# Indices of the expert gathers: copied unit by unit by GpSimd from a two-block buffer, in place of being read straight from a one-block buffer

## Chip, cores and metric

The kernel runs on one core of one Trainium2 chip. The metric is device time in microseconds (us) of one execution.

## What is computed

One decoder layer runs over 1024 prompt tokens and 8 sample tokens: an RWKV-7 mixer beside a gated MLP, then PEER, then a gated embedding and a final norm. The change touches PEER alone. PEER picks, for each token, 8 heads x 16 = 128 experts out of 16,384, each of them one row of 1024 floats in `U` and one in `V`:

```python
def block(args):                       # 128 tokens at a time
    x_b, e_b, g_b = args               # tokens, their 128 expert indices, their 128 gates
    u_rows = jnp.take(U, e_b, axis=0)
    act = jax.nn.gelu(jnp.einsum('tkd,td->tk', u_rows, x_b).astype(jnp.float32), approximate=False) * g_b
    v_rows = jnp.take(V, e_b, axis=0)
    return jnp.einsum('tk,tkd->td', act.astype(v_rows.dtype), v_rows)
```

The indices come from a top-16 over two halves of 128 keys and a second top-16 over their 256 sums; `eidx = first * 128 + second`.

## The kernel before

The tokens go in blocks of 128, one token per partition. Iteration `i` of the main loop does three things at once: `front(i)`, all of the layer up to the choice of experts for block `i`; the experts (PEER) of block `i - 1`; and `tail(i)`, what follows PEER, for block `i - 2`. Iteration 0 has no experts, iterations 1 to 8 have them (2 to 7 are a hardware loop, so `i` is a register there), and two short ones finish.

The 128 experts of a block are 32 units (`UNITS`) of 4 (`UNIT`). For each expert, GpSimd (POOL) issues two indirect DMAs of 128 rows x 4 KB = 512 KB: `gather_u` into one of 8 slots of `uring` (L687) and `gather_v` into one of 8 slots of `vring` (L697). `gather_u(i, n, j)` waits until the row that used its slot has been multiplied (`u_used`); `gather_v(i, n, j)` waits until VectorE or TensorE has added up expert `j` of unit `n - 2` (`vve_used`, `vpe_used`). The issue order on POOL is: four u gathers of unit 0, and then for every unit `n` and `j = 0..3` the u gather of unit `n + 1` and the v gather of unit `n`. An issue of a gather reads one column of the index tile `eidx` (128 partitions x 128 columns, one column per expert).

VectorE (DVE) takes each u row times the tokens (`tensor_tensor_reduce`, L1696: CUSTOM_DVE_ANT_0, in the profile), ScalarE (ACT) the gelu of a unit, DVE the gates (L1677). The v rows are added up by DVE (L1689) or, as diagonal matrices built by ACT, by TensorE (L1017): 1 to 4 experts of a unit go to TensorE (`PE_SHARE`). Between the experts every engine's program holds the stages of `front` and `tail`, in an order written out by hand and spread over the 128 experts by weights (`drive`, `STAGE_WEIGHTS`, `SPREAD`): after each expert so many stages as are due. The order on an engine is fixed when the program is built. SyncE (SP) streams the dense weights through 4 slots of `wbuf`.

`eidx` is written by DVE in two halves of 64 columns (`choose`, L1512). The first half for block `i` is written in the last stage of `front(i)`, "expert", while the experts of block `i - 1` still run; since these read the same tile, DVE first waits there until TensorE has added up unit 15 of them (`vpe_used`, L1511). The second half is written by `late(i - 1)` early in the next iteration. POOL waits for `topk_done` at the start of a block and for `late_done` before it gathers for unit 16.

`settle(eng)` is a semaphore increment that stands behind waits on register values. `link(ins)` makes an engine wait for its own instruction.

Of the kernel before, what the change touches and what calls it, by code (L numbers as in the profile page):

```python
# [28 lines left out]
U32 = mybir.dt.uint32  # L29
# [5 lines left out]
P = 128  # L35
# [12 lines left out]
HK = H * TOPK  # L48
# [2 lines left out]
SLOTS = 4  # L51
LEVELS = 6
NU, NV = 8, 8
UNIT = 4
UNITS = HK // UNIT
SPREAD = 123
# [8 lines left out]
def pe_experts(n):  # L65

    share = PE_SHARE[max(start for start in PE_SHARE if start <= n)]
    return {1: (2,), 2: (0, 2), 3: (0, 1, 2), 4: (0, 1, 2, 3)}[share]


def ve_experts(n):

    return tuple(j for j in range(UNIT) if j not in pe_experts(n))

# [3 lines left out]

def summed(who, i, n, j=UNIT - 1):

    if n < 0:
        i, n = i - 1, n + UNITS
    return (i - 1) * PER_BLOCK[who] + sum(len(who(m)) for m in range(n)) + sum(e <= j for e in who(n))
# [108 lines left out]
def build(nc, a, outs):  # L192
# [5 lines left out]
    peer_u, peer_v = a["peer_u"][0], a["peer_v"][0]  # L198
# [8 lines left out]
    with ctx:  # L207
        sb = lambda name, shape, dt=F32: ctx.enter_context(nc.sbuf_tensor(name, shape, dt))
        sems = {}

        def sig(name):

            if name not in sems:
                sems[name] = ctx.enter_context(nc.semaphore(name))
            return sems[name]
# [29 lines left out]
        wbuf = sb("wbuf", [P, SLOTS, 2 * WC])  # L245
        uring = sb("uring", [P, NU, D])
        vring = sb("vring", [P, NV, D])

        x = sb("x", [P, D])
        xT = sb("xT", [P, KT, P])  # L250
# [19 lines left out]
        e1 = sb("e1", [P, HK])  # L270
        e2 = sb("e2", [P, HK])
        gate = sb("gate", [P, HK])
        eidx = sb("eidx", [P, HK], U32)

        px = sb("px", [P, D])
        pgate = sb("pgate", [P, HK])
# [1 line left out]
        accv = sb("accv", [P, D])  # L278
        ph = sb("ph", [P, 2, UNIT])
        pg = sb("pg", [P, 2, UNIT])  # L280
        pact = sb("pact", [P, 2, UNIT])
        sdg = sb("sdg", [P, NS, NS])
# [28 lines left out]
        def settle(eng):  # L311

            eng.sem_inc(sig("settled_" + eng_name[id(eng)]), 1)
# [13 lines left out]
        def wait_pos(eng, s, v):  # L327
            if not isinstance(v, int) or v > 0:
                eng.wait_ge(s, v)
# [303 lines left out]
        @block.gpsimd  # L633
        def _(gp):
            eng_name[id(gp)] = "gp"
            steps = [0]

            def link(ins):
                steps[0] += 1
                ins.then_inc(sig("gp_step"), 1)  # L640
                gp.wait_ge(sig("gp_step"), steps[0])

            def select(out, pattern, base, mult, op=ALU.is_ge, fill=0.0):
                link(gp.affine_select(out=out, in_=out, compare_op=op, fill=fill, base=base, pattern=pattern, channel_multiplier=mult))

            link(gp.memset(xm[0:1, :], 0.0))
            gp.sem_inc(sig("zero_row"), 1)
            link(gp.memset(ident[:, :], 0.0))
            select(ident[:, :], [[-1, P]], 0, 1, ALU.not_equal, 1.0)
            link(gp.memset(m_back[:, :], 0.0))  # L650
            select(m_back[:, :], [[-1, P]], 0, 1, ALU.not_equal, -1.0)
            select(m_back[:, :], [[-1, P]], 1, 1, ALU.not_equal, 1.0)
            link(gp.memset(diag8[:, :, :], 0.0))
            select(diag8[:, :, :], [[1, NS], [-1, NS]], 0, 0, ALU.not_equal, 1.0)
            for m, off in ((m_causal, 0), (m_incl, 0), (m_strict, -1)):
                link(gp.memset(m[:, :], 1.0))
                select(m[:, :], [[1, P]], off, -1)
                if m is not m_causal:
                    select(m[:, CH:P], [[0, CH]], -CH, 1)
            link(gp.memset(chunk_of[:, :], 1.0))  # L660
            select(chunk_of[:, 0:1], [[0, 1]], CH - 1, -1)
            select(chunk_of[:, 1:2], [[0, 1]], -CH, 1)
            link(gp.memset(m_level[:, :, :], 0.0))
            for m in range(LEVELS):
                w = 1 << m
                up = m_level[:, m, :].rearrange("p (b u w) -> p b u w", u=2, w=w)[:, :, 1, :]
                nb = P // (2 * w)
                link(gp.memset(up, 1.0))
                select(up, [[-2 * w, nb], [0, w]], 0, 1)
                select(up, [[2 * w, nb], [0, w]], w - 1, -1)  # L670
            link(gp.memset(m_pairT[:, :], 1.0))
            select(m_pairT[:, :].rearrange("p (b u) -> p b u", u=2)[:, :, 1], [[0, CH]], -1, 0)
            select(m_pairT[:, :], [[-1, P]], -1, 1, ALU.is_equal)
            link(gp.iota(iota_i[:, :], pattern=[[1, TOPK]], base=0, channel_multiplier=0))
            for k, value in enumerate((RMS_EPS, LN_EPS, GN_EPS)):
                link(gp.memset(eps[:, k:k + 1], value))
            gp.sem_inc(sig("consts_ready"), 1)

            def expert_rows(n, j):

                return bass.IndirectOffsetOnAxis(ap=eidx[:, n * UNIT + j:n * UNIT + j + 1], axis=0)

            def gather_u(i, n, j):
                s = n % 2 * UNIT + j
                wait_pos(gp, sig("u_used"), (i - 1) * HK + n * UNIT + j - NU + 1)
                settle(gp)
                gp.indirect_dma_start(uring[:, s, :], None, peer_u, expert_rows(n, j)).then_inc(sig(f"u{s}_full"), 16)  # L687

            def gather_v(i, n, j):
                s = n % 2 * UNIT + j  # L690
                if not isinstance(i, int) or i > 1 or n >= 2:
                    if j in pe_experts((n - 2) % UNITS):
                        gp.wait_ge(sig("vpe_used"), summed(pe_experts, i, n - 2, j))
                    else:
                        gp.wait_ge(sig("vve_used"), summed(ve_experts, i, n - 2, j))
                    settle(gp)
                gp.indirect_dma_start(vring[:, s, :], None, peer_v, expert_rows(n, j)).then_inc(sig(f"v{s}_full"), 16)  # L697

            def expert(i, n, j):

                if n == 0 and j == 0:
                    gp.wait_ge(sig("topk_done"), i)
                    settle(gp)
                    for jj in range(UNIT):
                        gather_u(i, 0, jj)
                if n + 1 < UNITS:
                    if j == 0 and n + 1 == UNITS // 2:
                        gp.wait_ge(sig("late_done"), i)
                        settle(gp)
                    gather_u(i, n + 1, j)  # L710
                gather_v(i, n, j)

            def peer_sample():
                gp.wait_ge(sig("handed"), NB + 1)
                for t in range(NS):
                    gp.indirect_dma_start(uring[:, t, :], None, peer_u, bass.IndirectOffsetOnAxis(ap=sidx[:, t:t + 1], axis=0)).then_inc(sig(f"u{t}_full"), 16)
                for t in range(NS):
                    gp.wait_ge(sig("sxt_used"), t + 1)
                    gp.indirect_dma_start(vring[:, t, :], None, peer_v, bass.IndirectOffsetOnAxis(ap=sidx[:, t:t + 1], axis=0)).then_inc(sig(f"v{t}_full"), 16)

            def nothing(i):
                return
                yield

            drive(nothing, nothing, nothing, expert, lambda i: None, lambda i: None, peer_sample, gp)


# [537 lines left out]
        def _(ve):  # L1265
            eng_name[id(ve)] = "ve"
            steps = [0]
            v = nc.vector

            def link(ins):  # L1270

                steps[0] += 1
                ins.then_inc(sig("ve_step"), 1)
                ve.wait_ge(sig("ve_step"), steps[0])
# [56 lines left out]
            def front(i):  # L1331
# [126 lines left out]
                ve.sem_inc(sig("x_norm_done"), 1)  # L1458

                yield from choose(i, n, 0, "")  # L1460
                if not prompt:
                    yield from choose(i, n, 1, "Z")
# [5 lines left out]
            def choose(i, n, part, mark):  # L1468
# [3 lines left out]
                mine = slice(HH * TOPK * part, HH * TOPK * (part + 1))  # L1472
# [33 lines left out]
                    link(v.tensor_reduce(dst, one.rearrange("p (j k) -> p j k", k=TOPK), AX.X, ALU.add))  # L1506
                yield f"{mark}expert"
                link(stt(e1[0:n, mine], e1[0:n, mine], float(NK), e2[0:n, mine], ALU.mult, ALU.add))
                if n == P:
                    if part == 0 and (not isinstance(i, int) or i > 0):  # L1510
                        ve.wait_ge(sig("vpe_used"), summed(pe_experts, i, UNITS // 2 - 1))  # L1511
                    link(v.tensor_copy(eidx[:, mine], e1[:, mine]))  # L1512
                ve.wait_ge(sig("cv_exp"), 2 * i + part + 1)
                link(v.tensor_reduce(st[0:n, 48:48 + HH], c3(gate_h), AX.X, ALU.add))
                link(v.reciprocal(st[0:n, 48:48 + HH], st[0:n, 48:48 + HH]))
# [3 lines left out]
            def late(i):  # L1519

                yield from choose(i, P, 1, "L")
                ve.sem_inc(sig("late_done"), 1)
# [229 lines left out]
```

## Time and profile before

| | |
|---|---|
| time, median of 3 runs | 4227.41 us (4218.86 to 4229.37) |
| profiled execution, its own time | 4227.41 us |
| its span, first to last instruction | 4225.7 us |
| granted TensorE clock, mean | 0.866 |
| PE, DVE, POOL, ACT busy | 73%, 73%, 57%, 21% |
| HBM read | 1386.84 MB, mean 331 GB/s with what is written |

Busy time is that of instructions; a DMA issued by POOL counts on POOL for the time that its issue takes, and its data move later. "Idle before" is the time in which the engine stood ahead of an instruction, with what ended it; "issue" means that nothing in the profile was waited for. The blocks with experts begin at about 278, 722, 1199, 1680, 2162, 2640, 3117 and 3586 us.

### The profile page before, as it was taken

How to read it: one execution, taken by the hardware profiler on the slowest of the kernel's cores; microseconds unless marked ns; L12 is line 12 of the kernel's file. 1: busy time of each engine (PE TensorE's matmuls, PEld its weight loads, DVE VectorE, ACT ScalarE, POOL GpSimd, SP SyncE). 2: the span in 40 equal slices, each digit the busy share in tenths (PEclk: the TensorE clock that was granted, in tenths of full speed). 3: DMA queues.
4: the chain of work that ended last, by engine and by line, in shares of the span. 5: the costliest groups of instructions: out<-in, count | busy, mean ns of one | idle time of the engine just before them, and what ended most of it. 6: DMA issues, size and time to landing. Idle time of an engine off the chain costs nothing.

```text
span 4225.7 us, 43665 instructions
## 1 busy us (share of the span) xinstructions
PE 3074.1 (73%) x11794; PEld 1728.8 (41%) x11794; DVE 3068.8 (73%) x6161; ACT 867.3 (21%) x1753; POOL 2393.8 (57%) x2113
## 2 busy tenths in 40 slices
PE   6846787678776778768776787768776787763766
PEld 3742455236532455235432454325442455211431
DVE  2467886879577876868577886779578886778582
ACT  2111211221131212221121211222121212220112
POOL 1016766567556765558556674657556674565541
PEclk8878899879988899979998799889988899876778
DMA  4169899989999899989999799989999899998975
GB/s 157 45 230 383 321 368 393 385 307 355 380 359 370 302 369 351 381 307 349 365 358 395 267 371 374 373 320 351 368 354 396 298 365 378 352 334 300 355 261 203
DMA packets 453900, 1399.88 MB, mean 331 GB/s; under 512 B 44129, under 2 KB 55681, under 8 KB 453650
## 3 DMA queue, kind: packets, MB, share of 16 engines
q0 software_dynamic: 297216, 1082.26, 68.2%
q1 hardware_dynamic: 156434, 314.66, 20.5%
q8 instruction: 110, 1.80, 0.2%
q14 instruction: 140, 1.15, 0.1%
HBM read 1386.84 MB, written 9.93 MB: 331 GB/s over the span
## 4 chain that ended last, share of the span: by engine, by line
PE 33%; DVE 31%; DMA 20%; issue 10%; ACT 4%; PEld 1%; POOL 1%; DVEq 0%; SPq 0%; ACTq 0%; POOLq 0%; PEldq 0%
PE peer_acc L1017 11%; DMA wbuf<-in_w_in_dram 9%; DVE uring L1696 7%; PE bank L776 5%; DMA wbuf<-in_peer_wq_dram 4%; DMA wbuf<-in_w_out_dram 3%; DVE accv L1689 3%; PE bank L879 2%; PE bank L932 2%; DMA vring<-in_peer_v_dram,eidx 2%; PE bank L930 1%; DVE feat L1528 1%; PE bank L737 1%; PE bank L994 1%; PE bank L934 1%
## 5 line engine op out<-in xcount | busy, mean ns | idle before, releaser
L697 POOL DMA_INDIRECT vring<-in_peer_v_dram,eidx x1024 | 1208.9, 1181 | 950.4 <-PE peer_acc L1017 574.2
L687 POOL DMA_INDIRECT uring<-in_peer_u_dram,eidx x1024 | 1154.7, 1128 | 782.8 <-issue 549.5
L1017 PE MATMUL peer_acc<-vring,dg 128*128 128x512 f32 x2368 | 1274.5, 684 | 412.5 <-ACT dg L1065 405.6
L1696 DVE CUSTOM_DVE_ANT_0 uring<-uring,px 128x1024 f32<-128x1024 f32 x1024 | 1239.3, 1220 | 141.8 <-DMA uring<-in_peer_u_dram,eidx 54.9
L1017 PEld LDWEIGHTS peer_acc<-vring,dg 128*128 128x128 f32 x2368 | 488.9, 218 | 1032.8 <-issue 682.9
L776 PE MATMUL bank<-wbuf,xT 128*128 128x512 f32 (+3 forms) x1440 | 688.5, 626 | 258.8 <-DMA wbuf<-in_w_in_dram 175.1
L1689 DVE SCALAR_TENSOR_TENSOR accv<-vring,pact,accv 128x1024 f32<-128x1024 f32 x424 | 545.0, 1285 | 52.6 <-DMA vring<-in_peer_v_dram,eidx 37.2
L776 PEld LDWEIGHTS bank<-wbuf,xT 128*128 128x128 f32 (+1 forms) x1440 | 271.5, 197 | 668.2 <-issue 294.9
L879 PE MATMUL bank<-xT,wbuf 128*128 128x128 f32 (+1 forms) x2304 | 292.9, 284 | 51.5 <-DMA wbuf<-in_peer_wq_dram 48.8
L879 PEld LDWEIGHTS bank<-xT,wbuf 128*128 128x128 f32 x2304 | 285.0, 204 | 76.2 <-DMA wbuf<-in_peer_wq_dram 61.1
L1065 ACT ACTIVATE dg<-ident,pact 128x128 f32<-128x128 f32 x592 | 201.2, 393 | 560.1 <-DVE pact L1677 556.1
L1065 ACT ACT_TABLE_LOAD x212 | 272.0, 1283 | 20.0 <-DMA z<-in_x_prompt_dram 13.7
L1065 ACT ACTIVATE pg<-ph 128x4 f32<-128x4 f32 x257 | 52.7, 205 | 819.9 <-DVE ph L1696 802.5
L737 PE MATMUL bank<-ident,z 128*128 128x128 f32 (+1 forms) x288 | 51.3, 336 | 191.6 <-ACT z L1065 106.1
L1526 DVE MAX8 sv<-feat 128x8 f32<-128x128 f32 (+1 forms) x144 | 41.7, 289 | 144.3 <-ACT feat L1065 139.4
L737 PEld LDWEIGHTS bank<-ident,z 128*128 128x128 f32 (+1 forms) x288 | 41.9, 182 | 220.2 <-issue 220.2
L1448 DVE TENSOR_TENSOR x<-bank,x 128x512 f32<-128x512 f32 (+1 forms) x18 | 12.4, 690 | 142.5 <-PE bank L776 142.5
L1355 DVE TENSOR_TENSOR xm<-bank,feat 128x512 f32<-128x512 f32 (+1 forms) x32 | 20.0, 624 | 122.1 <-PE bank L815 122.1
L1677 DVE TENSOR_TENSOR pact<-pg,pgate 128x4 f32<-128x4 f32 x256 | 40.3, 158 | 88.9 <-ACT pg L1065 88.9
L1065 ACT ACTIVATE xm<-bank 128x512 f32<-128x512 f32 (+1 forms) x36 | 19.9, 553 | 407.4 <-PE bank L879 407.4
L1065 ACT ACTIVATE uv<-bank 128x512 f32<-128x512 f32 (+4 forms) x61 | 31.4, 528 | 293.6 <-PE bank L776 240.7
L1696 DVE DVE_READ_ACCUMULATOR2_ANT ph<- 128x1 f32 x1024 | 82.2, 80 | 0.0
(285 smaller groups left out, 3297.3 us busy)
## 6 DMA issues: line engine op xcount, KB each, us to landing
wbuf<-in_w_in_dram SPq DMA_DIRECT2D x198, 512.0 KB, 10.8
wbuf<-in_peer_wq_dram SPq DMA_DIRECT2D x144, 512.0 KB, 9.0
wbuf<-in_w_out_dram SPq DMA_DIRECT2D x72, 512.0 KB, 11.1
wbuf<-in_ple_gate_w_dram SPq DMA_DIRECT2D x72, 512.0 KB, 6.9
uring<-in_peer_u_dram,eidx POOLq DMA_INDIRECT x1024, 7.6
vring<-in_peer_v_dram,eidx POOLq DMA_INDIRECT x1024, 7.7
wbuf<-in_ple_w_dram SPq DMA_DIRECT2D x18, 512.0 KB, 8.0
feat<-in_shift_mu_dram SPq DMA_DIRECT2D x9, 896.0 KB, 14.4
```

Source lines behind the costliest of these rows:

```text
L687: gp.indirect_dma_start(uring[:, s, :], None, peer_u, expert_rows(n, j)).then_inc(sig(f"u{s}_full"), 16)
L697: gp.indirect_dma_start(vring[:, s, :], None, peer_v, expert_rows(n, j)).then_inc(sig(f"v{s}_full"), 16)
L737: return nc.tensor.transpose(out, in_, ident[0:n, 0:n])
L776: last = mm(b[0:n, 0:width(name)], xT[:, k, 0:n], w[:, j, :], start=(k == 0), stop=(k == KT - 1))
L879: last = mm(b[:, c * P:c * P + n], w[:, j, c * P:(c + 1) * P], xT[:, k, 0:n], start=(k == 0 and c == 0), stop=(k == KT - 1 and c == 3))
L930: heads4(i, f"X{g}{m}", lambda b, h, hh: mm(hd(b, h), hd(CT[g], h), hd(TIg, h), start=True, stop=True), g)
L932: heads4(i, f"TXt{g}{m}", lambda b, h, hh: mm(hd(b, h), hd(XXg, h), hd(TTg, h), start=True, stop=True), g)
L934: heads4(i, f"TX{g}{m}", lambda b, h, hh: mm(hd(b, h), hd(TTg, h), hd(XXg, h), start=True, stop=True), g)
L1017: last = mm(acc[c][:, :], dg[:, n % 2, at, :], vring[:, s, c * 512:(c + 1) * 512], start=(n + at == 0), stop=(n == UNITS - 1 and j == pe_e ...
L1065: return nc.scalar.activation(out, in_, f, **kw)
L1689: ins = stt(accv[:, :], vring[:, s, :], act_j, accv[:, :], ALU.mult, ALU.add)
L1696: v.tensor_tensor_reduce(out=uring[:, s, :], in0=uring[:, s, :], in1=px[:, :], scale=1.0, scalar=0.0, op0=ALU.mult, op1=ALU.add, accum_out ...
```

## The change

`eidx` becomes two blocks wide (256 columns); block `i` uses columns `(i % 2) * 128` on. DVE's two writes of indices go to that half, also for the 8 sample tokens, and DVE's wait for `vpe_used` ahead of the first is gone. On POOL a new tile `idx_c` (128 partitions x 4 units x 4 columns) holds the indices of 4 units. Ahead of the first u gather of each unit, POOL copies that unit's 4 columns from `eidx` into `idx_c` (`copy_idx`), waits for its own copy, and then issues gathers that read `idx_c`. Ahead of the copy it waits until the unit that used this slot of `idx_c`, 4 units back, has been multiplied and added up (three waits on values that are registers in the loop).

```diff
+NI = 4
...
+        idx_c = sb("idx_c", [P, NI, UNIT], U32)
...
-        eidx = sb("eidx", [P, HK], U32)
+        eidx = sb("eidx", [P, 2 * HK], U32)
...
-            def expert_rows(n, j):
-
-                return bass.IndirectOffsetOnAxis(ap=eidx[:, n * UNIT + j:n * UNIT + j + 1], axis=0)
+            def copy_idx(i, n):
+
+                g = (i - 1) * UNITS + n
+                if not isinstance(i, int) or i > 1 or n >= NI:
+
+                    gp.wait_ge(sig("u_used"), (g - NI + 1) * UNIT)
+                    gp.wait_ge(sig("vpe_used"), summed(pe_experts, i, n - NI))
+                    settle(gp)
+                    gp.wait_ge(sig("vve_used"), summed(ve_experts, i, n - NI))
+                    settle(gp)
+                at = ((i - 1) % 2) * HK + n * UNIT
+                src = eidx[:, at:at + UNIT] if isinstance(i, int) else eidx[:, bass.ds(at, UNIT)]
+                gp.tensor_copy(idx_c[:, n % NI, :], src).then_inc(sig("idx_copied"), 1)
+                gp.wait_ge(sig("idx_copied"), g + 1)
+                settle(gp)

             def gather_u(i, n, j):
                 s = n % 2 * UNIT + j
                 wait_pos(gp, sig("u_used"), (i - 1) * HK + n * UNIT + j - NU + 1)
                 settle(gp)
-                gp.indirect_dma_start(uring[:, s, :], None, peer_u, expert_rows(n, j)).then_inc(sig(f"u{s}_full"), 16)
+                gp.indirect_dma_start(uring[:, s, :], None, peer_u, bass.IndirectOffsetOnAxis(ap=idx_c[:, n % NI, j:j + 1], axis=0)).then_inc(sig(f"u{s}_full"), 16)
...
-                gp.indirect_dma_start(vring[:, s, :], None, peer_v, expert_rows(n, j)).then_inc(sig(f"v{s}_full"), 16)
+                gp.indirect_dma_start(vring[:, s, :], None, peer_v, bass.IndirectOffsetOnAxis(ap=idx_c[:, n % NI, j:j + 1], axis=0)).then_inc(sig(f"v{s}_full"), 16)

             def expert(i, n, j):

                 if n == 0 and j == 0:
                     gp.wait_ge(sig("topk_done"), i)
                     settle(gp)
+                    copy_idx(i, 0)
                     for jj in range(UNIT):
                         gather_u(i, 0, jj)
                 if n + 1 < UNITS:
-                    if j == 0 and n + 1 == UNITS // 2:
-                        gp.wait_ge(sig("late_done"), i)
-                        settle(gp)
+                    if j == 0:
+                        if n + 1 == UNITS // 2:
+                            gp.wait_ge(sig("late_done"), i)
+                            settle(gp)
+                        copy_idx(i, n + 1)
                     gather_u(i, n + 1, j)
                 gather_v(i, n, j)
...
-                if n == P:
-                    if part == 0 and (not isinstance(i, int) or i > 0):
-                        ve.wait_ge(sig("vpe_used"), summed(pe_experts, i, UNITS // 2 - 1))
-                    link(v.tensor_copy(eidx[:, mine], e1[:, mine]))
+                at = (i % 2) * HK + HK // 2 * part
+                link(v.tensor_copy(eidx[0:n, at:at + HK // 2] if isinstance(i, int) else eidx[:, bass.ds(at, HK // 2)], e1[0:n, mine]))
```

## Rows read from the trace of the kernel before

**Rows 1.** The page: engines, then the chain that ended last, by line.

```profile
PE 3074.1 (73%) x11794; PEld 1728.8 (41%) x11794; DVE 3068.8 (73%) x6161; ACT 867.3 (21%) x1753; POOL 2393.8 (57%) x2113
...
PE 33%; DVE 31%; DMA 20%; issue 10%; ACT 4%; PEld 1%; POOL 1%; DVEq 0%; SPq 0%; ACTq 0%; POOLq 0%; PEldq 0%
PE peer_acc L1017 11%; DMA wbuf<-in_w_in_dram 9%; DVE uring L1696 7%; PE bank L776 5%; DMA wbuf<-in_peer_wq_dram 4%; DMA wbuf<-in_w_out_dram 3%; DVE accv L1689 3%; PE bank L879 2%; PE bank L932 2%; DMA vring<-in_peer_v_dram,eidx 2%; PE bank L930 1%; DVE feat L1528 1%; PE bank L737 1%; PE bank L994 1%; PE bank L934 1%
```

**Rows 2.** The page's costliest groups: the two gathers, on POOL.

```profile
L697 POOL DMA_INDIRECT vring<-in_peer_v_dram,eidx x1024 | 1208.9, 1181 | 950.4 <-PE peer_acc L1017 574.2
L687 POOL DMA_INDIRECT uring<-in_peer_u_dram,eidx x1024 | 1154.7, 1128 | 782.8 <-issue 549.5
```

**Rows 3.** The index tile: DVE's write of it, duration min/median/max in ns.

```profile
L1512 DVE CAST eidx<-e x16: 194/195/243, 275.6 to 3700.4; 128x64 uint32<-128x64 f32 x16
its engine sat idle before it (us, times) until:
```

**Rows 4.** POOL in stretches: length, busy (instructions), PEclk, DMA share, GB/s.

```profile
479.90:605.70 125.80, 99.33 (x87) 0.94 0.98 365
...
1869.40:2038.80 169.40, 135.54 (x112) 0.92 0.93 344
...
3766.60:3838.40 71.80, 56.54 (x51) 0.73 0.94 346
sum 1210.40, POOL 964.22; mean POOL 120.53
```

**Rows 5.** The same for the first of six shorter stretches.

```profile
839.20:878.10 38.90, 31.24 (x26) 0.86 1.03 401
```

**Rows 6.** Waits of DVE from 1869.4 to 2038.8: us in total, times, longest.

```profile
DVE accv L1689 <- DMA vring<-in_peer_v_dram,eidx: 5.6, 5, 3.3
DVE uring L1696 <- DMA uring<-in_peer_u_dram,eidx: 2.7, 4, 0.8
```

**Rows 7.** Groups of DVE in the same stretch.

```profile
L1696 DVE CUSTOM_DVE_ANT_0 uring<-uring,px 128x1024 f32<-128x1024 f32 x53 | 64.4, 1219 | 3.7 <-DMA uring<-in_peer_u_dram,eidx 2.7 <-DVE uv L1329 0.2 <-DVE feat L1376 0.2
L1689 DVE SCALAR_TENSOR_TENSOR accv<-vring,pact,accv 128x1024 f32<-128x1024 f32 x24 | 30.8, 1285 | 5.6 <-DMA vring<-in_peer_v_dram,eidx 5.6
```

**Rows 8.** Line L687 in the same stretch: issue to landing.

```profile
DMA to landing us min/median/max: 5.2/6.6/12.3
```

**Rows 9.** Timeline of POOL, then of DVE, at 1965: start, us.

```profile
1965.71 1.05 POOL L697 DMA_INDIRECT vring<-in_peer_v_dram,eidx  x1 [0.30 <-issue]
1967.06 0.94 POOL L687 DMA_INDIRECT uring<-in_peer_u_dram,eidx  x1 [0.30 <-issue]
1968.30 1.96 POOL L697 DMA_INDIRECT vring<-in_peer_v_dram,eidx  x1 [0.30 <-issue]
...
1964.73 1.21 DVE L1696 CUSTOM_DVE_ANT_0 uring<-uring,px 128x1024 f32<-128x1024 f32 x1
...
1967.02 1.30 DVE L1689 SCALAR_TENSOR_TENSOR accv<-vring,pact,accv 128x1024 f32<-128x1024 f32 x1
1968.24 1.21 DVE L1696 CUSTOM_DVE_ANT_0 uring<-uring,px 128x1024 f32<-128x1024 f32 x1
```

**Rows 10.** Timeline at 300: what a gather waited for, and the gather.

```profile
299.81 0.08 DVE L1696 DVE_READ_ACCUMULATOR2_ANT ph<- 128x1 f32 x1
...
300.70 0.94 POOL L687 DMA_INDIRECT uring<-in_peer_u_dram,eidx  x1 [1.96 <-DVE ph L1696]
```

**Rows 11.** Timeline of POOL in the setup, each behind a wait for itself.

```profile
16.61 0.14 POOL L674 IOTA iota_i<- 128x16 int32 x1
16.81 0.41 POOL L676 MEMSET eps<- 128x1 f32 x3
```

**Rows 12.** Timeline at the start of a block: its first gather, DVE's first use.

```profile
1679.87 1.21 POOL L687 DMA_INDIRECT uring<-in_peer_u_dram,eidx  x1 [3.45 <-DVE ph L1696]
...
1686.05 1.23 DVE L1696 CUSTOM_DVE_ANT_0 uring<-uring,px 128x1024 f32<-128x1024 f32 x1 [0.20 <-DVE px L1621]
```

**Rows 13.** Waits of POOL from 1680 to 1869: us in total, times, longest.

```profile
POOL vring L697 <- PE peer_acc L1017: 23.9, 5, 14.8
POOL uring L687 <- DVE ph L1696: 21.2, 6, 8.9
```

## The prediction

> **What bounds the kernel now.** I read the page first, then POOL's waits, then POOL stretch by stretch, and then one such stretch on DVE. The page says that no engine is full: PE and DVE stand at 73%, POOL at 57%, and the chain that ended last gives POOL 1% [rows 1]. It also shows DMA for dense weights (`wbuf`) at 9 + 4 + 3 = 16% of the chain. From this alone one would call POOL idle enough to take more work. The groups say why that is too quick: the 2048 gathers keep POOL busy for 2364 us, and part of its idle time is no waiting at all [rows 2]. On the timeline each gather follows the one before by 0.30 us even where nothing is waited for, and an undisturbed gather takes 0.94 us [rows 9]. So POOL's own pace is 1.24 us a gather, 9.9 us for the 8 gathers of a unit, and more where a gather is held up.
>
> I then looked for stretches in which POOL never stands longer than these 0.30 us. There are eight long ones, one in each block: 87 gathers, then six times 112 (in the stretches from 912.8, 1388.0, 1869.4, 2350.6, 2827.7 and 3299.7; the last of these has one short wait), then 51 [rows 4]. The row proves it by itself: 135.54 us busy and 112 x 0.305 = 34.2 us of gaps are 169.7 us, and the stretch is 169.4 us long. Together they hold 87 + 672 + 51 = 810 gathers, 101 units, 12.0 us a unit (1210.4 / 101). In them POOL is at its own limit. That it is the limit of the kernel there is to be seen on DVE: in one of them DVE stands nine times for a gather that has not landed, 8.3 us in all [rows 6], though the rings have 8 slots each. The rows arrive just in time or late, and there is next to nothing in hand. DMA is close by but not full: 344 GB/s, where a shorter stretch reaches 401 GB/s at a share of 1.03 [rows 4, 5]. Elsewhere POOL waits for slots, 45 us in the 189 us ahead of the stretch from 1869.4 alone [rows 13], and could take more work for nothing.
>
> **Removed: DVE's wait, and a one-block tile.** The wait stood ahead of the first write of indices. That stage is the last of `front`, due near expert 123 of 128, in unit 30, and it waits for unit 15. DVE was never idle ahead of any of the 16 writes [rows 3]. Its removal gives 0. The writes keep their size (195 ns) and get a register as offset in the loop: 16 instructions, nothing I count.
>
> **Added: the three waits ahead of a copy.** Copying for unit n + 1 waits until unit n - 3 is used up. POOL has by then issued the v gathers of unit n - 1, each of which waited for the same expert of unit n - 3, and the u gathers of unit n, which waited for unit n - 2. All three waits are met before they are reached; they never cost a stand, only the sequencer's time, which runs under the preceding gather.
>
> **Added: 256 copies (32 units x 8 blocks), each with a wait for itself.** This is where it costs. What is queued behind the copy on POOL is every later gather, and DVE and TensorE wait for those. Before, the sequencer prepared the next gather while the last ran, hence 0.30 us between them. The wait for the copy ends that once per unit: nothing of the next gather can be prepared until the copy is complete. What it then takes is in the trace: DVE's accumulator read ends at 299.89 and the gather that waited for it starts at 300.70, 0.81 us later [rows 10].
> - From the end of the gather before to the copy: between 0.06 us (instructions that wait for their predecessor, (16.81 - 16.61 - 0.14), [rows 11]) and 0.30 us [rows 9]. I take 0.15.
> - The copy of 128 x 4 words: no copy on POOL is in the trace. Nearest are 0.14 us each (0.41 / 3, with their waits) for 128 x 1 and 0.14 us for 128 x 16 [rows 11]. I take 0.14.
> - From its end to the next gather's start: 0.81 us, and 0.10 for the second wait and the register arithmetic of `gather_u` that now come after it. No row shows the latter alone; it is bounded by 0 and by one gap of 0.30.
> - Less the 0.30 us that stood there anyway.
>
> That is 0.15 + 0.14 + 0.81 + 0.10 - 0.30 = 0.90 us.
> - Holding by DVE. A gather is held while L1696 runs: the gather of 1965.71 starts inside the L1696 that ends at 1965.94 and ends 0.82 us after that; the one of 1968.30 starts inside the one that ends at 1969.45, takes 1.96 us and ends 0.81 us after it; the one of 1967.06 lies beside L1689 and takes 0.94 [rows 9]. I let the copy be held in the same way. L1696 runs 64.4 of 169.4 us, 38% [rows 7], and what is left of it is 0.61 us on average: 0.23 us.
>
> Sum: 1.13 us a unit. Bounds: if the gather behind the copy were prepared anyway, only the 0.14 us of the copy remain; if every copy also met a whole L1696, it would be 0.90 + 1.22 = 2.1 us.
>
> The Trainium skill (SBUF — State Buffer, section Who interferes with whom) says that a DVE instruction with two SBUF inputs contends with a GpSimd instruction that reads SBUF, and not with one that only writes; whichever starts first holds the pair to its end. The trace agrees with the first half only in part, since its gathers are held by L1696 and not by L1689, though both have two inputs. By the rule the copy, which reads, would be held by L1689 too, and by those 0.69 us operations that have both inputs in SBUF.
>
> **What of it lies on the path.** In the eight long stretches a unit takes POOL 1.13 us longer and nothing absorbs it: 101 x 1.13 = 114 us. At the ends of a stretch there is something in hand, and I take off two units a block (8 x 2 x 1.13 = 18 us). With fewer gathers in flight they land sooner: median 6.6 us, least 5.2 [rows 8], 1.4 us given back once a block, 11 us. The six short stretches (26 gathers) are at 401 GB/s, so there DMA is the limit and the issue has something in hand [rows 5]: 0. At the start of a block DVE uses the first u row 6.2 us after its gather starts, at once when it has landed [rows 12]; the copy for unit 0 puts about 0.9 us ahead of it, partly under DVE's other work: 3 us over the blocks. Everywhere else (256 - 101 - 20 = 135 copies) POOL waits for slots, and the copies eat that. Sum: 114 - 18 - 11 + 3 = 88 us. The profiled execution took 4227.41 us, which is also the median, so the forecast is 4227.4 + 88 = 4315 us.
>
> **Rivals.**
> 1. *The copies are hidden.* POOL has 1 - 0.57 = 43% idle, and the chain gives it 1%. DVE is nearly as full as POOL in the long stretches, so it could be the limit and merely look late. Then 13 us or less: 4227 to 4240. Against it: DVE stands for gathers in the very stretches. It also happens if the added time per unit is as low as 0.14 us (101 x 0.14 = 14 us less the ends). Chance 0.12.
> 2. *The copy is held by more of DVE's work.* L1689 is 30.8 of 169.4 us (18%) with 0.64 us left on average, 0.12 us more [rows 7]. Taking the other operations with two SBUF inputs as no more than that, a unit costs 1.37 us: 101 x 1.37 - 22 - 11 + 3 = 108 us, 4335 us. With DVE back to back and the copy last in turn each time, 2.1 us: 101 x 2.1 - 34 - 11 + 3 = 170 us, 4397 us. This is the rule of the Trainium skill named above. Chance 0.12.
> 3. *Faster.* Where weights bind (16% of the chain, 676 us), gathers and weights share full DMA queues. A slower POOL spreads its gathers, and the weights land sooner. Were 5% of those 676 us won, that is 34 us: 4193 us if nothing is lost in the long stretches. It decides only where the added time per unit is under about 0.35 us there. The number of gathers is the same, and where weights bind it is the slots and not POOL that time the gathers, which speaks against it. Chance 0.04.
> 4. *The change does not do what it says:* that the removed wait gives nothing is already part of the forecast.
>
> **How the numbers follow.** The forecast (POOL-bound stretches stretched by 0.4 to 1.5 us a unit, 4250 to 4370 us) has 0.72. The range for 8 in 10 leaves out the faster case, rival 1 below 4240 and the far end of rival 2: 4242 to 4390 us. Under and over 0.3% (12.7 us, about what a measurement of this kernel can tell from no change): slower 0.84, same 0.12, faster 0.04.
>
> **What would show it.** A new group on POOL, a copy into `idx_c`, x256, of 0.1 to 0.2 us (0.3 to 0.5 on average where it is held; over 0.6 is rival 2). The idle time ahead of the first u gather of a unit is 0.8 to 1.1 us and nobody but POOL's own copy ended it. The stretches of 112 gathers take 181 to 186 us in place of 169, with DMA at about 0.86 and 315 GB/s. DVE's and TensorE's waits for landing gathers grow by some 80 us over the kernel, POOL's waits for L1017 and L1696 shrink by 100 us or more, DVE's and PE's busy times stay. The write of indices has no wait, as before. The prediction is wrong if POOL's gap behind the copy is 0.3 us, or if it is 1 us and the long stretches are nevertheless no longer, which would mean that DVE or DMA had been the limit in them.

## The result and the profile after

The changed kernel takes 4335.99 us (median of 4 runs, 4325.5 to 4348.64) beside 4223.57 us for the kernel before on the same chips: ratio 1.0267, 95% interval 1.0234 to 1.0299. It is slower by 112 us; 88 us were forecast.

The page of the changed kernel, engines, then the chain by engine, answers to [rows 1]; the groups of POOL answer to [rows 2]. Line 693 is the copy.

```profile
PE 3125.1 (72%) x11794; PEld 1765.5 (41%) x11794; DVE 3078.1 (71%) x6163; ACT 866.0 (20%) x1753; POOL 2508.4 (58%) x2369
...
PE 28%; DVE 25%; DMA 20%; issue 15%; POOL 8%; ACT 3%; POOLq 0%; SPq 0%; DVEq 0%; PEld 0%; ACTq 0%; PEldq 0%
```

```profile
L701 POOL DMA_INDIRECT uring<-in_peer_u_dram,idx_c x1024 | 1193.1, 1165 | 599.2 <-issue 224.0 <-POOL idx_c L693 185.7 <-DVE ph L1711 138.7
L711 POOL DMA_INDIRECT vring<-in_peer_v_dram,idx_c x1024 | 1169.8, 1142 | 844.1 <-PE peer_acc L1034 467.8 <-issue 288.0 <-DVE ph L1711 85.2
L693 POOL COPY idx_c<-eidx 128x4 uint32 (+1 forms) x256 | 115.4, 451 | 282.9 <-DVEq L1298 261.3 <-DVE ph L1711 16.8 <-issue 3.7
```

POOL got only 115 us of busy time more and is still idle for 42% of the span, but its share of the chain went from 1% to 8%. The second cost is not busy time at all: the u gather behind a copy waited for it, 185.7 us where the trace names the copy.

How a unit looks now is seen on the timeline of POOL (start, us):

```profile
1994.22 1.10 POOL L693 COPY idx_c<-eidx 128x4 uint32 x1
1996.28 1.04 POOL L701 DMA_INDIRECT uring<-in_peer_u_dram,idx_c  x1 [0.97 <-POOL idx_c L693]
...
2008.32 0.20 POOL L693 COPY idx_c<-eidx 128x4 uint32 x1
2009.48 0.96 POOL L701 DMA_INDIRECT uring<-in_peer_u_dram,idx_c  x1 [0.97 <-POOL idx_c L693]
```

The copy starts when the gather before it ends, takes 0.19 to 0.20 us by itself and more where DVE holds it, and the next gather starts 0.97 us after its end, in place of 0.30.

Where the time went is best seen between the same instructions of both kernels. These are the stretches of the fourth block with experts from its first v gather to that of unit 12, and from there to that of unit 25 (length, then busy time of the engines, granted clock, DMA share, GB/s), first in the kernel before:

```profile
1686.40:1881.90 195.50, 135.96 (x287) 57.64 (x285) 145.58 (x295) 46.58 (x80) 112.06 (x96) 0.85 0.91 344
1881.90:2042.90 161.00, 125.94 (x697) 87.01 (x698) 142.13 (x233) 34.10 (x78) 125.47 (x104) 0.91 0.95 352
```

and in the changed one:

```profile
1735.10:1929.30 194.20, 135.30 (x282) 56.79 (x280) 145.20 (x296) 47.60 (x83) 111.30 (x109) 0.84 0.92 347
1929.30:2102.50 173.20, 132.24 (x703) 90.29 (x704) 142.65 (x231) 33.61 (x78) 132.87 (x117) 0.90 0.91 323
```

Units 0 to 11 take as long as before, copies and all. Units 12 to 24 take 12.2 us more (mean of blocks 2 to 7: 17.3 us, from 160.3 to 177.6, and 1 us less either side of them), while DVE does the same work, 142 us, in more time, and DMA falls from 352 to 323 GB/s. The stretches without a slot wait of POOL are again one or two in a block, the first, a middle one and the sum of the nine being (instructions include the copies):

```profile
427.60:622.40 194.80, 149.04 (x135) 0.85 0.92 328
...
1915.30:2107.20 191.90, 147.16 (x130) 0.90 0.91 320
...
sum 1410.00, POOL 1083.34; mean POOL 120.37
```

They hold 847 gathers, 106 units, 13.3 us a unit; before it was 12.0 us [rows 4]. DVE waits for gathers 20.2 us in the middle one, where it had waited 8.3 us in the stretch of the kernel before [rows 6]:

```profile
DVE uring L1711 <- DMA uring<-in_peer_u_dram,idx_c: 15.4, 11, 2.4
DVE accv L1704 <- DMA vring<-in_peer_v_dram,idx_c: 4.8, 10, 1.2
```

Over the whole kernel DVE's waits for gathers that have not landed grow from 92 to 203 us; the lines are the kernel before and then the changed one:

```profile
DVE uring L1696 <- DMA uring<-in_peer_u_dram,eidx: 54.9, 48, 6.1
DVE accv L1689 <- DMA vring<-in_peer_v_dram,eidx: 37.2, 37, 4.6
...
DVE uring L1711 <- DMA uring<-in_peer_u_dram,idx_c: 153.7, 112, 6.3
DVE accv L1704 <- DMA vring<-in_peer_v_dram,idx_c: 49.4, 82, 2.3
```

TensorE's granted clock is lower in units 12 to 24 as well (0.87 to 0.90 in place of 0.89 to 0.91 in blocks 3 to 7, and 0.80 in place of 0.92 in block 2), and TensorE is busy 11 us longer there in a block. But POOL waits for no slot in the long stretches, so what sets its pace there is not TensorE. No run holds the clock fixed, so a share of it in the 112 us is not excluded; tensor_sums_1, below, ran at a clock of 0.83 and lost 19 us.

### The profile page after: what moved, and what is told of

Same layout as the page of the kernel before. It is cut to its first block, busy times and chain, and to the rows that moved or that the text cites. A ratio compares the mean times of both kernels' runs of the same rounds, so it can differ in the third digit from the quotient of the medians.

```text
span 4332.9 us, 45282 instructions
## 1 busy us (share of the span) xinstructions
PE 3125.1 (72%) x11794; PEld 1765.5 (41%) x11794; DVE 3078.1 (71%) x6163; ACT 866.0 (20%) x1753; POOL 2508.4 (58%) x2369
## 4 chain that ended last, share of the span: by engine, by line
PE 28%; DVE 25%; DMA 20%; issue 15%; POOL 8%; ACT 3%; POOLq 0%; SPq 0%; DVEq 0%; PEld 0%; ACTq 0%; PEldq 0%
PE peer_acc L1034 9%; DMA wbuf<-in_w_in_dram 9%; PE bank L793 5%; DVE uring L1711 5%; POOL vring L711 4%; POOL uring L701 4%; DMA wbuf<-in_peer_wq_dram 3%; DMA wbuf<-in_w_out_dram 3%; PE bank L896 3%; DVE accv L1704 2%; DMA vring<-in_peer_v_dram,idx_c 2%; DMA uring<-in_peer_u_dram,idx_c 1%; DVE feat L1543 1%; PE bank L754 1%; PE bank L1011 1%
## 5 line engine op out<-in xcount | busy, mean ns | idle before, releaser
L711 POOL DMA_INDIRECT vring<-in_peer_v_dram,idx_c x1024 | 1169.8, 1142 | 844.1 <-PE peer_acc L1034 467.8
L701 POOL DMA_INDIRECT uring<-in_peer_u_dram,idx_c x1024 | 1193.1, 1165 | 599.2 <-issue 224.0
L1704 DVE SCALAR_TENSOR_TENSOR accv<-vring,pact,accv 128x1024 f32<-128x1024 f32 x424 | 544.9, 1285 | 64.6 <-DMA vring<-in_peer_v_dram,idx_c 49.4
L693 POOL COPY idx_c<-eidx 128x4 uint32 (+1 forms) x256 | 115.4, 451 | 282.9 <-DVEq L1298 261.3
```

The costliest lines, as they stand in the source:

```text
L693: gp.tensor_copy(idx_c[:, n % NI, :], src).then_inc(sig("idx_copied"), 1)
L701: gp.indirect_dma_start(uring[:, s, :], None, peer_u, bass.IndirectOffsetOnAxis(ap=idx_c[:, n % NI, j:j + 1], axis=0)).then_inc(sig(f"u{s} ...
L711: gp.indirect_dma_start(vring[:, s, :], None, peer_v, bass.IndirectOffsetOnAxis(ap=idx_c[:, n % NI, j:j + 1], axis=0)).then_inc(sig(f"v{s} ...
L1704: ins = stt(accv[:, :], vring[:, s, :], act_j, accv[:, :], ALU.mult, ALU.add)
```

## Experiments

Ratios are to the kernel before, run on the same chip.

| run | median us | before, us | ratio, 95% interval |
|---|---|---|---|
| half_copies | 4230.31 | 4226.97 | 1.000 (0.997 to 1.003) |
| copy_ahead | 4256.73 | 4226.97 | 1.0074 (1.0034 to 1.0115) |
| idle_copy_all | 4323.83 | 4226.97 | 1.0233 (1.0195 to 1.0271) |
| stt_before | 4224.37 | 4226.97 | 1.001 (0.999 to 1.003) |
| idle_copy_long | 4340.02 | 4226.14 | 1.0262 (1.0219 to 1.0305) |
| idle_copy_rest | 4223.61 | 4226.14 | 0.9994 (0.9973 to 1.0015) |
| idle_memset | 4309.12 | 4226.14 | 1.0194 (1.0155 to 1.0233) |
| double_copy | 4364.45 | 4226.14 | 1.0335 (1.0297 to 1.0373) |
| tensor_sums_3 | 4300.93 | 4229.3 | 1.0155 (1.0101 to 1.021) |
| tensor_sums_1 | 4247.99 | 4229.3 | 1.0045 (1.0015 to 1.0075) |

**Which part of the change: half_copies.**

```diff
-        idx_c = sb("idx_c", [P, NI, UNIT], U32)
+        idx_c = sb("idx_c", [P, HK], U32)
...
+                if n % (UNITS // 2):
+                    return
...
-                gp.tensor_copy(idx_c[:, n % NI, :], src).then_inc(sig("idx_copied"), 1)
+                gp.tensor_copy(idx_c[:, n * UNIT:n * UNIT + HK // 2], src).then_inc(sig("idx_copied"), 1)
```

> The change as it is (two-block index tile, no wait on DVE, gathers that read the copied indices), but with two copies a block, of 64 columns each, at units 0 and 16, in place of 32 of 4 columns: 16 copies in all. Theory (POOL's pace): the loss comes from the number of copies that POOL waits for, so at most 16 x 1.4 = 22 us stay, most of it hidden: 4224 to 4240 us. Rival (the layout, the writes with a register offset, or the lost wait cost the time): it stays at 4320 to 4350 us.

Measured: no difference. The layout, the writes with a register offset and the lost wait stay in this kernel and cost and give nothing that can be told (the interval is 13 us to either side); the number of copies that POOL waits for is the loss.

**Whether it is the copy and its wait alone: idle_copy_all.**

```diff
+            COPIED = tuple(range(32))
+
+            def copy_idle(i, n):
+
+                if n not in COPIED:
+                    return
+                gp.tensor_copy(idle_c[:, :], ident[:, 0:UNIT]).then_inc(sig("idx_copied"), 1)
+                gp.wait_ge(sig("idx_copied"), (i - 1) * len(COPIED) + COPIED.index(n) + 1)
+                settle(gp)
...
+                    copy_idle(i, 0)
...
+                    if j == 0:
+                        copy_idle(i, n + 1)
                     gather_u(i, n + 1, j)
```

> The kernel before, with a copy of 128 x 4 constants into a tile that nobody reads and a wait for it, ahead of each of the 256 units; nothing else of the change. Theory: this alone is the loss, 4315 to 4345 us. Rival (the index tile, its register offsets or the three waits ahead of a copy cost part of it): near 4225 to 4290 us.

Measured: +97 us. That is 14 us less than the change, and the two intervals together leave 35 us less or 7 us more. The trace of the changed kernel says more of the three waits ahead of a copy: 250 of the 256 copies start with no idle time of POOL ahead of them. The other six are each the first of a block, and POOL stands there in idle_copy_all too, which has no such waits (20.5 and 17.3 us for five of them, and 261 and 262 us ahead of the very first).

**Where in the block: idle_copy_long and idle_copy_rest.** The same with `COPIED = range(12, 25)`, and with the other 19 units.

> The kernel before with the idle copy and its wait (128 x 4 constants into a tile that nobody reads) in units 12 to 24 of each block alone: 104 of the 256, nearly all of them in the long stretches in which POOL never waited. Theory: three quarters or more of the 97 us that 256 of them cost, 4295 to 4325 us. Rival (the cost is in every copy alike, 0.38 us each): 104 x 0.38 = 39 us, 4266 us.

> The same in units 0 to 11 and 25 to 31 alone: 152 of the 256, where POOL mostly waited for slots. Theory: under a third of the 97 us, 4227 to 4255 us, chiefly through the starts of blocks. Rival (every copy alike): 152 x 0.38 = 58 us, 4285 us.

Measured: 104 copies in units 12 to 24 cost 114 us, all that 256 cost and more than the range that I expected (its upper end is 4325 us, measured were 4340); 152 copies elsewhere cost nothing (the interval is 11 us less to 6 us more). This is the clearest of the runs: the same copy and wait on the same engine are worth 1.1 us in one place and nothing that can be told in the other. In the second kernel the groups of POOL show the copies and their gap (122 times), with no effect on the end:

```profile
L698 POOL DMA_INDIRECT uring<-in_peer_u_dram,eidx x1024 | 1159.1, 1132 | 537.6 <-issue 247.4 <-DVE ph L1710 145.2 <-POOL idle_c L690 115.9
L690 POOL COPY idle_c<-ident 128x4 f32<-128x4 f32 x152 | 65.1, 428 | 283.5 <-DVEq L1295 266.3 <-issue 16.6
```

**Copy or wait: copy_ahead and idle_memset.** The first, with `NI = 8`, puts a unit of gathers between a copy and the wait for it: `see_idx(i, n)` is the wait, and the copy is that of the unit behind:

```diff
-                        copy_idx(i, n + 1)
+                        see_idx(i, n + 1)
...
+                        if n + 2 < UNITS:
+                            copy_idx(i, n + 2)
```

> The change with each copy issued one unit earlier (8 slots in place of 4 for copied units) and its completion waited for only at the unit that needs it, so that gathers stand between copy and wait: 256 copies as before, but POOL's queue never runs dry for them. Theory: of the 1.34 us that a unit got longer in the long stretches, the 0.97 us gap behind the copy shrinks to 0 to 0.3 us, and 0.2 to 0.5 us a unit stay for the copy itself and its being held by DVE: 4240 to 4275 us. Rival (what costs is the copy and DVE's hold on it, not the wait for it): 4310 us or more.

Measured: 30 us in place of 112. The timeline of POOL shows what is left:

```profile
1964.64 0.94 POOL L714 DMA_INDIRECT vring<-in_peer_v_dram,idx_c  x1 [0.30 <-issue]
1965.59 0.19 POOL L693 COPY idx_c<-eidx 128x4 uint32 x1
1965.95 0.97 POOL L704 DMA_INDIRECT uring<-in_peer_u_dram,idx_c  x1 [0.16 <-issue]
```

The copy takes as long as in the changed kernel (0.457 us on average), but the gap behind it is 0.16 us. A unit pays 0.46 + 0.16 - 0.30 = 0.32 us. Three quarters of the loss (82 of 112 us) went with the wait right behind the copy. That what it costs is the lost preparation of the next gather is my reading of the gap.

The second run keeps the wait and replaces the copy by `gp.memset(idle_c[:, :], 0.0)`, which reads nothing.

> The kernel before with a memset of 128 x 4 in place of the idle copy, in all 256 units, and the same wait: an instruction that writes and reads nothing. Theory (DVE holds POOL's reads): the copy's 0.47 us on average fall to 0.10 us, the gap of 0.97 us behind it stays, so a unit gets some 0.9 us longer in place of 1.3: 4285 to 4312 us. Rival (DVE holds its writes too): 0.4 us or more on average and the time of the idle copies, 4324 us.

Measured: +83 us, in the range of the theory; the interval (4292 to 4325 us) reaches the rival's 4324 us, and what decides is the trace. There the memset takes 0.12 us and is never held (0.128 us at most, where a copy takes up to 2.27 us), 0.35 us less than the copy. Of the 35 us that this would be over 101 units, 14 us are seen beside idle_copy_all, which is within the noise of the two. Gathers became longer, as the groups of POOL show, this kernel first and then idle_copy_all:

```profile
L708 POOL DMA_INDIRECT vring<-in_peer_v_dram,eidx x1024 | 1218.5, 1190 | 866.4 <-PE peer_acc L1031 506.0 <-issue 293.8 <-DVE ph L1710 64.2
L698 POOL DMA_INDIRECT uring<-in_peer_u_dram,eidx x1024 | 1175.1, 1148 | 619.5 <-DVE ph L1710 223.5 <-issue 221.2 <-POOL idle_c L690 120.4
L690 POOL MEMSET idle_c<- 128x4 f32 x256 | 30.5, 119 | 283.0 <-DVEq L1295 262.3 <-issue 20.6
```

```profile
L698 POOL DMA_INDIRECT uring<-in_peer_u_dram,eidx x1024 | 1187.9, 1160 | 596.7 <-issue 233.1 <-POOL idle_c L690 186.4 <-DVE ph L1710 135.2
L708 POOL DMA_INDIRECT vring<-in_peer_v_dram,eidx x1024 | 1170.4, 1143 | 832.7 <-PE peer_acc L1031 469.2 <-issue 289.8 <-DVE ph L1710 70.7
L690 POOL COPY idle_c<-ident 128x4 f32<-128x4 f32 x256 | 119.5, 467 | 280.5 <-DVEq L1295 262.2 <-issue 17.3
```

The v gathers took 48 us more and the u gathers 13 us less, against 89 us saved on the copies. As I read it, part of what DVE does not hold in one POOL instruction it holds in the next.

**Twice the cost: double_copy.** A second copy and wait behind each.

> The changed kernel with a second copy and a second wait behind each (constants into a tile that nobody reads): 512 copies. Theory (POOL's pace): the second adds its own 0.5 us and some 0.15 us of hand-over, the gap of 0.97 us ahead of the next gather stands only once; 0.65 us x 112 units and a little where the long stretches grow: 60 to 95 us more than the changed kernel, 4395 to 4430 us. Rival (after the first copy DVE or DMA is the limit again): 20 us more or less.

Measured: by the ratios 29 us more than the change ((1.0335 - 1.0267) x 4226; each interval is 14 to 16 us wide to either side, some 21 us for the difference). The theory missed, its 60 us lie outside; the rival's 20 us do not. The gap between the copies is 0.16 us as I thought, though the second waits for the first, and the second takes 0.48 us. The u gathers fell from 1.165 to 1.116 us on average, the v gathers rose from 1.142 to 1.153 us, and DVE's waits for gathers grew once more, from 203 to 258 us, which speaks against DVE as the limit. Why the second copy costs so much less than the first stays open. The gap of 0.97 us stands once a unit, behind the second copy.

**Is POOL or DVE the limit: stt_before, tensor_sums_3, tensor_sums_1.**

```diff
-                v.tensor_tensor_reduce(out=uring[:, s, :], in0=uring[:, s, :], in1=px[:, :], scale=1.0, scalar=0.0,
-                                       op0=ALU.mult, op1=ALU.add, accum_out=ph[:, n % 2, j:j + 1]).then_inc(sig("u_used"), 1)
+                stt(uring[:, s, :], uring[:, s, :], 1.0, px[:, :], ALU.mult, ALU.mult,
+                    accum_out=ph[:, n % 2, j:j + 1]).then_inc(sig("u_used"), 1)
```

> The kernel before, with the custom multiply-and-reduce of DVE (1.22 us, which held POOL's gathers while it ran) replaced by scalar_tensor_tensor with a sum output, the form of the other big DVE operation, beside which gathers were seen to take 0.94 us. Theory (POOL's pace binds in the long stretches): the gathers fall from 1.19 to about 0.95 us there, a unit of POOL from 12.0 to about 10.1 us; DVE at 88% busy is the next limit, about 15 to 20 us a block: 4080 to 4170 us. Rival (DVE was the limit there and POOL only looked late): scalar_tensor_tensor takes 0.06 us more, 1024 of them 65 us, and the kernel gets slower: 4240 to 4290 us. If the new instruction holds the gathers too, 4220 to 4280 us and the gathers stay at 1.19 us.

Measured: no difference. The new instruction takes 1.221 us, as the old one, and holds the gathers just the same. This is the third case that I had named, 4220 to 4280 us. So this run tells nothing of what freedom from the holds would be worth. It did show that my reading of who holds was wrong; more below.

`PE_SHARE[13] = 3`, and then `= 1`, in the kernel before:

> The kernel before with three in place of two of a unit's four v rows added up by TensorE in units 13 to 25, one in place of two by DVE. One DVE instruction of 1.28 us with two inputs in SBUF is gone from each such unit. Theory (POOL's pace, to which DVE's hold on gathers belongs): gathers are held less, 1.19 us to about 1.14 us each, a unit in the long stretches 12.0 to about 11.6 us: 101 x 0.4 = 40 us less at best, 4185 to 4225 us. Rival (TensorE becomes the limit: 13 more matmul groups of 2.4 us a block on 131 of 169 us busy, 31 us a block, at 95% full): 4240 to 4320 us.

> The opposite: one v row by TensorE, three by DVE in units 13 to 25. DVE gets 13 x 1.28 = 17 us a block more on 150 of 169 us busy, and POOL's gathers are held more often. Theory: both lengthen the long stretches, DVE is then the limit at 167 + us: 4250 to 4330 us. Rival (there is slack on DVE because it waits for gathers): 4225 to 4240 us.

Measured: +72 and +19 us, both slower. The first is the rival's range and not the theory's; the second, 4248 us, lies between the two ranges. With three sums TensorE takes over: POOL's waits for it grow from 574 to 640 us, and gathers are held hardly less (1.161 and 1.124 us for v and u against 1.181 and 1.128). With one, POOL's waits for the multiplications of DVE grow from 307 to 391 us, which points to DVE, but the granted clock is also 0.83 in place of 0.87, and no run tells the two apart. That the share of 2 balances the engines so that a load on POOL shows at once is argued, not shown. No version found beats the kernel before.

## Why the prediction came out as it did

**The removed wait gives nothing: right.** half_copies has it removed and is level with the kernel before.

**The three added waits are met already: right,** by the 250 copies that start with no idle time ahead, and level with idle_copy_all within the noise.

**POOL's eight long stretches are where it costs, and the rest is free: right,** and shown by idle_copy_long and idle_copy_rest. I had 3 us for the starts of blocks; that is too little for idle_copy_rest to tell from none. The signs came too: DVE's waits for gathers grew by 111 us where some 80 were forecast, and POOL's for L1017 and L1696 shrank by 143 us, from 902 to 759 us, where 100 us or more were forecast. The stretches are mostly longer than the 181 to 186 us that I said (191.9 us in the middle one, with DMA at 0.91 and 320 GB/s), since they now hold 847 gathers in place of 810.

**The price of a unit was mis-sized:** 1.13 us in the sum, 1.36 us measured (1410.0 / 105.9 - 1210.4 / 101.25). By terms:
- Copy with hold: 0.14 + 0.23 = 0.37 us forecast; 0.51 us in these stretches.
- From the ends of copy and gather to the next gather: 0.15 + 0.81 + 0.10 = 1.06 us forecast; nothing ahead of the copy and 0.97 us behind it.
- Gathers themselves: the forecast leaves them unchanged without a reason. From the sums, 964.22 / 810 = 1.190 us before and (1083.34 - 106 x 0.51) / 847 = 1.215 us after, 0.2 us a unit. Why they got longer is not shown.

With 1.36 in place of 1.13, the forecast's sum is 101 x 1.36 - 22 - 11 + 3 = 107 us; the profiled executions stand 107 us apart and the medians 112. What I took off at the ends of the stretches and for faster landings (median to landing 7.7 us before, 6.9 after) was thus about right as a whole, though the stretches also grew from 101 to 106 units. That it comes out to the microsecond is luck, since none of these terms was measured by itself.

**The step that failed is who holds POOL.** I read one gather beside L1689 that took 0.94 us [rows 9] and concluded that L1689 holds none. That gather had started 0.04 us into L1689, 0.03 us before the end of the L1696 ahead of it, and passed between the two. The changed kernel's timeline, POOL and then DVE, shows a gather and a copy held by the same operation, now L1704:

```profile
371.69 1.87 POOL L701 DMA_INDIRECT uring<-in_peer_u_dram,idx_c  x1 [0.30 <-issue]
...
412.06 0.69 POOL L693 COPY idx_c<-eidx 128x4 uint32<-128x4 uint32 x1
...
371.47 1.28 DVE L1704 SCALAR_TENSOR_TENSOR accv<-vring,pact,accv 128x1024 f32<-128x1024 f32 x1 [0.80 <-DVE pact L1692]
...
411.37 1.35 DVE L1704 SCALAR_TENSOR_TENSOR accv<-vring,pact,accv 128x1024 f32<-128x1024 f32 x1
```

The gather ends 0.81 us after L1704 (373.56 and 372.75), the copy 0.03 us after it (412.75 and 412.72). Counted over the whole trace of before, of gathers that started at least 0.10 us after an operation's start and 0.12 us before its end, those that ended 0.81 us after it are 377 of 389 for L1696, 117 of 118 for L1689 and 17 of 17 for L1503 (both inputs in SBUF). Beside operations with an input in PSUM, 80 of 81 took 0.93 to 0.95 us. Of the 88 that started in the first 0.1 us of an L1689, as mine did, none waited for its end; of 115 in the first 0.1 us of an L1696, 110 did, and no run shows why the two differ there. The Trainium skill (SBUF — State Buffer, section Who interferes with whom) says just this of GpSimd instructions that read SBUF; the trace agrees, for the copies and for the gathers, whose issue reads an index tile, and idle_memset agrees for its other half, that one that only writes is not held (0.12 us, 256 times). My sentence that the trace agreed with it only in part was wrong. Rival 2 was built on that rule and gave 1.37 us a unit and 4335 us, which is what came out; I had given it 0.12. Its copy was right (0.49 us with the holds, 0.51 measured), and the rest was partly luck: it had 0.09 us too much for the gaps and nothing for the longer gathers, 0.2 us.

Rival 1 (hidden) is refuted by idle_copy_long, true of the other 152 copies. Rival 3 (faster) did not come: outside units 12 to 24 a block got shorter by 1 us on either side, and idle_copy_long, which has no copy in units 0 to 11, differs by 2.6 us there.

## What to carry to other kernels

Ask not how busy an engine is over the span but whether there are stretches in which it never waits for others; the copies cost there and nothing elsewhere. Do not take every further microsecond there at its full price: the second copy of double_copy cost 29 us, where 0.64 us in each of 106 units would be 68 us. A wait of POOL for its own small copy, with a gather next, cost five times the copy; put other work between the two, or do it seldom in larger pieces. Before saying that something does not contend, count all its cases in the trace, not one.

## What the runs showed of the hardware

- A copy of 128 x 4 words on POOL takes 0.19 us; behind a wait for it a gather starts 0.97 us later, in place of 0.30 us behind a gather without such a wait, and 0.16 us behind a copy whose wait comes a unit later. A second copy that waits for the first starts 0.16 us behind it.
- A DVE operation with both inputs in SBUF holds the gathers and copies of POOL that start while it runs: a held gather ends 0.81 us after it (377 of 389 beside L1696, 117 of 118 beside L1689), and a memset is not held at all (0.12 us each time). With memsets for copies, 89 us less on them came with 35 us more on the gathers.
- scalar_tensor_tensor with a sum output takes 1.221 us on 128 x 1024, as the custom multiply-and-reduce does, with a read of the accumulator behind it of 0.08 us.
